# More of the weight stream planned inside the delta rule: moving one knot of a static schedule

### Which function is being tuned?

```python
def _hybrid_mixer(h, mem, w_in, b_in, ...):
    proj = h @ w_in + b_in
    (a_qkv, a_z, a_beta, a_alpha, b_glu, b_z, c_q, c_kv, c_z,
     d_x, d_z, e_q, e_z, gates) = jnp.split(proj, offsets, axis=-1)
    ...
    ao = _gated_delta_rule(aq, ak, av, g, beta)      # 8 chunks of 128 tokens, one after the other
    ...
    bu = _causal_dwconv(glu_a * jax.nn.sigmoid(glu_b), b_dw_w, b_dw_b)   # 31 taps
    ...
    co = _swa_sinks(cq, ck, cv, c_sinks, band_bias)  # 8 windows of 128 tokens
    ...
    do = _rglru(dxc, ...)
    ...
    eo = jnp.einsum('bhsm,bmhd->bshd', ep, mv)       # attention to 256 memory rows
    ...
    branch_out = jnp.einsum('bsnw,nwd->bsnd', ys, w_br)
    gate = jax.nn.sigmoid(gates.reshape(B, S, N_BRANCHES, D_MODEL))
    return jnp.sum(gate * branch_out, axis=2) @ w_out
```

### Which lines change?

The knot between the two stretches moves from unit 86 to unit 93, at the same planned time, and the plan's end moves from 1013 to 975. So 59 units instead of 52 are planned in the delta rule's 466 us (7.9 us each instead of 9.0), and 32 instead of 39 in the windows' stretch, which has 259 us instead of 297 (8.1 us each instead of 7.6). No instruction is added or left out; the order of instructions on the engines changes.

```diff
-T_BAND, T_MEM, T_LRU, T_DELTA, T_PERIOD, T_AFTER, T_END = 90.0, 20.0, 70.0, 272.0, 46.0, 716.0, 1013.0
+T_BAND, T_MEM, T_LRU, T_DELTA, T_PERIOD, T_AFTER, T_END = 90.0, 20.0, 70.0, 272.0, 46.0, 716.0, 975.0
...
 def mixer_phase(nc, m, d, turned_plain):
     st = Stream(IN2_ORDER)
-    pace = Pace((0, 0.0), (34, 250.0), (86, T_AFTER), (len(st.units), T_END))
+    pace = Pace((0, 0.0), (34, 250.0), (93, T_AFTER), (len(st.units), T_END))
```

### Where does the old version spend its time?

One profiled execution on the slowest core, in us unless ns is written; L12 is line 12 of the kernel. 1 busy time (PEld: TensorE's weight loads), 2 busy tenths in 40 slices (PEclk: granted clock), 3 DMA queues, 4 the chain that ended last, 5 costly groups with the idle time before them and its releaser, 6 DMA issues. The chain is left out here.

```text
span 3003.6 us, 42534 instructions
## 1 busy us (share of the span) xinstructions
PE 2886.9 (96%) x16915; PEld 2288.8 (76%) x16915; DVE 1747.8 (58%) x2371; ACT 1196.5 (40%) x1837; POOL 625.1 (21%) x359
## 2 busy tenths in 40 slices
PE   8999898999999999999999999999999999999997
PEld 6676567788888888877677777778878788877885
DVE  4556767564554222665558777767566323358857
ACT  4334755343333111443643333323334333544433
POOL 1111013334543222430000000000000244431234
PEclk9999999999999999999999999999999999999998
DMA  4222000243335222343642122214332233456644
GB/s 157 97 85 74 22 22 12 96 160 112 107 107 226 90 97 98 137 162 119 119 109 64 50 75 68 68 47 150 111 116 95 96 112 108 162 216 224 246 150 135
DMA packets 146340, 337.97 MB, mean 113 GB/s; under 512 B 12640, under 2 KB 53856, under 8 KB 145888
## 3 DMA queue, kind: packets, MB, share of 16 engines
q1 hardware_dynamic: 119072, 270.49, 27.5%
q10 hardware_dynamic: 27072, 64.76, 5.5%
HBM read 234.54 MB, written 97.52 MB: 111 GB/s over the span
## 5 line engine op out<-in xcount | busy, mean ns | idle before, releaser
L2408 PE MATMUL psum<-normed_hi,w_hi 128*128 128x512 f32 x984 | 420.0, 427 | 4.0 <-PEq L185 3.4
L2410 PE MATMUL psum<-normed_hi,w_lo 128*128 128x512 f32 x984 | 387.2, 394 | 0.0
L2409 PE MATMUL psum<-normed_lo,w_hi 128*128 128x512 f32 x984 | 386.2, 392 | 0.0
L1557 POOL TENSOR_TENSOR w_lo<-raw,w_hi 128x1024 fp32r<-128x1024 f32 x79 | 195.8, 2479 | 651.0 <-ACT w_hi L1238 609.6
L2408 PEld LDWEIGHTS psum<-normed_hi,w_hi 128*128 128x128 f32 x984 | 186.4, 189 | 50.8 <-issue 14.5
L3811 POOL TENSOR_TENSOR w_lo<-raw,w_hi 128x1024 fp32r<-128x1024 f32 x1 | 3.4, 3426 | 1045.0 <-ACT w_hi L2050 1045.0
L2410 PEld LDWEIGHTS psum<-normed_hi,w_lo 128*128 128x128 f32 x984 | 186.0, 189 | 41.3
L2409 PEld LDWEIGHTS psum<-normed_lo,w_hi 128*128 128x128 f32 x984 | 186.9, 190 | 37.0 <-issue 6.2
L2050 ACT ACTIVATE buffer<-psum,par 128x512 f32<-128x512 f32 (+1 forms) x131 | 93.3, 713 | 294.0 <-PE psum L2410 279.8
L1238 ACT ACTIVATE w_hi<-raw 128x1024 fp32r<-128x1024 f32 x79 | 83.2, 1053 | 289.1 <-PE psum L1118 256.3
L1854 DVE TENSOR_TENSOR res<-psum,res 128x512 f32<-128x512 f32 x80 | 55.2, 690 | 210.4 <-PE psum L1118 210.4
(11 more groups left out here) (572 smaller groups left out, 7283.5 us busy)
## 6 DMA issues: line engine op xcount, KB each, us to landing
raw<-in_w_in SPq DMA_DIRECT2D x75, 512.0 KB, 4.1
scratch_in<-buffer ACTq DMA_DIRECT2D x59, 512.0 KB, 2.7
raw<-in_w_mlp SPq DMA_DIRECT2D x42, 512.0 KB, 3.5
scratch_gate<-gate_out ACTq DMA_DIRECT2D x60, 256.0 KB, 2.0
gate_in<-scratch_gate SPq DMA_DIRECT2D x27, 512.0 KB, 4.9
scratch_hid<-hidden_out ACTq DMA_DIRECT2D x44, 256.0 KB, 4.2
split_plain<-scratch_y SPq DMA_DIRECT2D x20, 512.0 KB, 7.9
raw<-in_w_br SPq DMA_DIRECT2D x18, 512.0 KB, 4.7
```

The source lines that it names most:

```text
L1557: pool.tensor_tensor(to[1].lo, to[0], to[1].hi.bitcast(F32), ALU.subtract).then_inc(w_lo, 1)
L2408: pe.matmul(out, hi, xh, start=k == 0, stop=False)
L2409: pe.matmul(out, hi, xl, start=False, stop=False)
L2410: mm = pe.matmul(out, lo, xh, start=False, stop=k == DC - 1)
```

### What were the times without the change?

| | before |
|---|---|
| median of 3 runs | 3004.7 us |
| profiled execution | 3005.36 us, span 3003.6 us |
| PE busy | 2886.9 us, 96% of the span |
| DVE busy | 1747.8 us, 58% |
| ACT busy | 1196.5 us, 40% |
| first and last matmul of the mixer's stream start at | 1323.4 and 2367.0 us |
| mean granted TensorE clock | 0.987 |

### What was predicted before the run?

The prediction took TensorE to bound the kernel, so only idle time could be won: 7 us at the inverse's levels plus some 5 us elsewhere, less 2 or 3 us for taps, about 10 us. It forecast 2995 us, range 2984 to 3007.

### Did it help?

Run time stayed within half a per cent, up by 0.16%.

The changed kernel took 3011.28 us (median of 20 runs, 3008.13 to 3017.12), the kernel before 3006.79 us (20 runs, 3003.95 to 3011.05). The ratio is 1.0016, with a 95% interval of 1.0010 to 1.0021. The profiled execution of the changed kernel took 3009.07 us, with a span of 3007.2 us.

The account below looks back on a forecast made before the run.

Parts of the forecast that it names:

- time goes over from one stretch into the other: Seven units, 38 us, leave the full windows' stretch; the delta rule's, with 22.8 us idle, grows by at least 15 us.
- the price of the long convolution's taps: Delta rule's stretch: about 12 taps of 1.27 us come onto busy VectorE and may delay the chain by 2 or 3 us.
- the filling of the idle time: Delta rule's stretch: a 13% denser stream covers some 0.15 us more per wait, 7 us over 8 chunks with 6 levels.
- 5 us of other waits: Delta rule's stretch: gaps too short to show as idle, with waits ahead of the other steps, may give some 5 us more.
- A gain per unit as the forecast assumed it: Delta rule's stretch: seven more units make the stream 13% denser, so each wait between dependent products gets some 0.15 us more cover.
- the windows' stretch would shrink by nearly 38 us: Windows' stretch: TensorE is full there, so losing seven units of about 5.5 us shortens it by nearly 38 us.
- The forecast's own case for a slower kernel: Windows' VectorE and ScalarE chain no longer hides under matmuls: 20 us off there, 25 onto delta's, about 3012 us; slower: chance 0.14.

### Why was the prediction wrong?

The main cause: the change moved matmuls and filled no idle time with them. In the profiled executions the delta rule's stretch took in 48 groups of the stream's matmuls (three matmuls each, 0.68 us, together 32.6 us) and became 32.8 us longer, with TensorE idle for 22.3 us as against 22.8 before; the windows' stretch behind it gave up 51 groups (34.7 us) and became only 29.3 us shorter. The 5.4 us between are 3.8 us of new idle time and 1.7 us of a clock that fell to 1.2 GHz for a while, and the kernel is 4.5 us slower by the medians (3011.28 against 3006.79 us).

- That time goes over from one stretch into the other was right. So, about, was the price of the long convolution's taps that came along (2 or 3 us): with the taps at their old planned times and all else changed, the idle time of the delta rule's stretch was 20.5 instead of 22.3 us, though the whole time does not show the difference.
- The step that failed is the filling of the idle time. The forecast read the 16.3 us ahead of the inverse's small products as waits for the copies of the level before, spread them over 8 chunks with 6 levels each as if each wait lacked a little cover, took 0.15 us off each (7 us), added 5 us of other waits, took off the taps, and came to a gain of 10 us. The idle time fell by 0.5 us. The traces have some 20 waits, and those of 1.2 us and more hold 14.4 us in 7 before and 13.9 us in 6 after. The long ones that were followed back end where ScalarE or VectorE has worked through something else first. The longest after, 3.62 us, stands behind 6.4 us on ScalarE: the copy of a finished unit out of PSUM (its eviction), the sigmoid's table, the sigmoid of the convolution's gate, a weight's rounding and the table back, all ahead of the logarithm that the delta rule waits for. The longest before, 3.52 us, stands behind another such piece, without the table back. With the sigmoid and its table loads left out of the changed kernel three of the six long waits shrank from 7.9 to 1.5 us, the idle time from 22.3 to 16.3 us, and the time to 3003.8 us; with nearly all of the taps' work left out the other three shrank from 6.0 to 2.9 us, and the idle time to 17.9 us. So each of the six hangs, at least in part, on what stands in the other engines' lists.
- A gain per unit as the forecast assumed it was not found in the other direction either: with seven units fewer in the delta rule's stretch than before, its idle time rose by 3.6 us, not by some 10 (the kernel took 3019.0 us, also for 7.1 us of idle time among the windows). Whether these 3.6 us are cover that was lost or waits at new places is not shown.
- That the windows' stretch would shrink by nearly 38 us was the second step that failed, if a smaller one. Only 51 groups left it at run time, 34.7 us instead of seven whole units, and 5.4 us of them were lost again. The forecast's own case for a slower kernel named this stretch, and its time, 3012 us, was close, but by luck: it had this stretch shrink by 20 us and the one before it grow by 25, which from 3004.7 us makes about 3010, and the stretches measured 29.3 and 32.8. Nor was thin cover the reason: with the most stream of all runs among the windows TensorE idled 7.1 us, and with the old spacing put back behind the new knot it idled 4.9 us up to the stream's end. The reason is where a unit's eviction and the next weight's rounding fall in ScalarE's list against a window's exponentials: one window's first exponential ended 3.97 us after its maximum was ready instead of 0.64, and TensorE stood still for 2.00 us. With the density left alone, and ScalarE's eviction and rounding and VectorE's half of the rounding planned 3 us later among the windows, the idle time fell from 4.1 to 1.5 us, this stretch became 4.5 us shorter, and the kernel took 3007.0 us (ratio to before 1.0010, interval 1.0001 to 1.0020). That interval overlaps with the change's own (1.0010 to 1.0021), so that the stretch is shown to be shorter by its trace, and the whole time only to go the same way.
- Left open: why the short waits of the delta rule's stretch (8.2 us in 14 before, 8.3 us in 13 after, of 0.2 to 1.2 us) did not get fewer, and about 1 us behind the mixer in the two profiles. The granted clock is part of every whole time: over the delta rule's stretch it was 0.98 or 0.99 in traces of the same plan, 4.5 us apart in length, while the idle times agreed within 0.3 us. So the idle times carry the argument here, and differences of a few us between whole times only where their intervals part.

### What carries over to other kernels?

Before more independent work is woven into a chain, list the chain's waits one by one with what each engine did in the microseconds ahead of it. Waits in which an engine's list is held by a burst, or by an item that waits for the filler itself, did not go with 13% more filler here; whether thin and many waits can be covered is not shown, as those of this chain did not shrink either. In a statically ordered kernel, moving one lane's pace also moves all that follows it on the other engines, so count the evictions and roundings that will stand ahead of the next chain's steps. And when an item is moved back on one engine, move its consumer on the next engine too: moving half of the pair here gave two new waits of 1.8 and 2.2 us for two old ones.

### What was not expected of the hardware?

A wait can cost more than its length. In the stretch of 10 us from 2270 of the changed kernel TensorE stood still for 2.00 us, and the granted clock was 0.83, one third of the time at 1.2 GHz, which adds 1.7 us. It does not always do so. The same wait of 2.00 us stands in the run with the taps' work left out, and there the clock stayed up; and in the changed kernel's delta rule stretch the clock fell behind waits of 2.82 us (0.67 from 1589 to 1594) and 3.62 us, but not behind one of 2.77 us. The clock (the share next to that of DMA) behind the 2.00 us with the taps left out, then in the changed kernel behind 3.62 and 2.77 us:

```profile
2267.00:2277.00 10.00, 8.00 (x53) 5.74 (x52) 6.43 (x11) 3.60 (x13) 0.00 (x0) 1.00 0.23 72
...
1984.00:1989.00 5.00, 5.00 (x49) 3.97 (x47) 3.12 (x4) 0.92 (x2) 0.00 (x0) 0.66 0.00 0
1641.00:1646.00 5.00, 4.93 (x28) 4.32 (x29) 4.37 (x7) 0.72 (x4) 0.00 (x0) 1.00 0.03 13
```

The Trainium skill (TensorE: Matmul & The Clock Gate, "What's actually happening") says that the clock falls to 1.2 GHz when TensorE has been idle. This case agrees in so far as each of these falls came behind a wait, the shortest of 2.00 us; that a wait of this length is not enough by itself, the first row shows.
